# Reading the rotated scan states out with four matmul operands instead of two

**Trace summary.** How to read it: one execution, slowest core, us unless ns; L and a number is a source line. 1 busy time by engine, 2 the same in 40 slices (tenths; PEclk the granted TensorE clock), 3 DMA queues, 4 the chain that set the end, 5 groups by cost and what they waited for, 6 DMA issues and landing times.

```text
span 1438.3 us, 17524 instructions
## 1 busy us (share of the span) xinstructions
PE 1410.7 (98%) x7044; PEld 1175.4 (82%) x7044; DVE 1233.2 (86%) x1273; ACT 884.1 (61%) x805; POOL 43.6 (3%) x51
## 2 busy tenths in 40 slices
PE   8999999999999999999999999999999999999997
PEld 6878999987878788888888888888888888888875
DVE  7986576645885999999999999999999999999997
ACT  4264444323264677777777777777777777777764
POOL 1001000002000200000000000000000000002000
PEclk9999999999999999999999999999999999999999
DMA  9506645541206799999999999999999999999991
GB/s 379 184 29 261 222 177 191 190 161 59 89 1 278 312 418 367 377 400 364 377 401 365 373 387 380 362 385 397 354 377 408 362 379 398 388 364 384 421 365 72
DMA packets 70679, 437.16 MB, mean 304 GB/s; under 512 B 7312, under 2 KB 15536, under 8 KB 20160
## 3 DMA queue, kind: packets, MB, share of 16 engines
q1 hardware_dynamic: 67616, 425.42, 76.6%
q10 hardware_dynamic: 1824, 6.36, 1.1%
q0 software_dynamic: 1152, 4.19, 0.7%
HBM read 424.90 MB, written 11.04 MB: 303 GB/s over the span
## 4 chain that ended last, share of the span: by engine, by line
PE 65%; issue 30%; POOL 2%; DVE 1%; DMA 1%; ACT 1%; SPq 0%; POOLq 0%; DVEq 0%; ACTq 0%
PE bank L915 37%; PE bank L889 18%; PE bank L561 2%; PE bank L948 1%; PE bank L568 1%; POOL RSTD L1363 1%; POOL STAT L1356 1%; PE bank L878 0%; DMA y_scratch<-YE 0%; DMA X<-x 0%; PE bank L846 0%; PE bank L713 0%; POOL YB L1398 0%; DVE WL L1876 0%; PE bank L528 0%
## 5 line engine op out<-in xcount | busy, mean ns | idle before, releaser
L1876 DVE TENSOR_TENSOR WL<-RING,WH 128x2048 fp32r<-128x2048 f32 x335 | 765.7, 2289 | 54.4 <-ACT WH L1269 44.3
L1269 ACT CAST WH<-RING 128x2048 fp32r<-128x2048 f32 x336 | 641.2, 1909 | 255.0 <-PE bank L915 192.2
L915 PE MATMUL bank<-WH,XGH 128*128 128x512 f32 x896 | 360.4, 402 | 0.8 <-DVE WL L1876 0.8
L915 PE MATMUL bank<-WH,XGL 128*128 128x512 f32 x896 | 350.8, 392 | 0.0
L915 PE MATMUL bank<-WL,XGH 128*128 128x512 f32 x896 | 349.2, 390 | 0.0
L915 PEld LDWEIGHTS bank<-WH,XGL 128*128 128x128 f32 x896 | 168.1, 188 | 37.3
L915 PEld LDWEIGHTS bank<-WH,XGH 128*128 128x128 f32 x896 | 168.2, 188 | 32.9 <-DVE WL L1876 1.4
L915 PEld LDWEIGHTS bank<-WL,XGH 128*128 128x128 f32 x896 | 168.7, 188 | 32.2
L889 PE MATMUL bank<-WH,ATH 128*128 128x512 f32 x448 | 138.6, 390 | 0.1
L889 PE MATMUL bank<-WL,ATH 128*128 128x512 f32 x448 | 138.3, 389 | 0.0
L889 PE MATMUL bank<-WH,ATL 128*128 128x512 f32 x448 | 138.2, 389 | 0.0
(11 more groups left out here) (275 smaller groups left out, 1431.1 us busy)
## 6 DMA issues: line engine op xcount, KB each, us to landing
RING<-w_moe SPq DMA_DIRECT2D x336, 1024.0 KB, 6.9
RING<-w_trunk SPq DMA_DIRECT2D x57, 1024.0 KB, 4.9
xg_scratch<-CST SPq DMA_DIRECT2D x8, 512.0 KB, 6.5
XT<-xg_scratch SPq DMA_DIRECT2D x7, 512.0 KB, 7.7
y_scratch<-YE ACTq DMA_DIRECT2D x7, 512.0 KB, 7.5
GB<-g_post ACTq DMA_DIRECT2D x4, 512.0 KB, 4.7
PAR<-params SPq DMA_DIRECT2D x1, 1920.0 KB, 13.9
CST<-consts SPq DMA_DIRECT2D x1, 1032.0 KB, 15.7
```

The costliest lines, as they stand in the source:

```text
L915: t = nc.tensor.matmul(bank[u % 2][0:SLOTS, :], x_[:, kt, :], w_[:, k, :], start=kt == 0 and o == 0, stop=kt == KT - 1 and o == 2)
L1269: nc.scalar.copy(WH[:, (n - 1) % NSPLIT, :], RING[:, (BASE_MOE + n - 1) % NSLOT, :]).then_inc(wh_done, 1)
L1876: TT(WL[:, (n - 1) % NSPLIT, :], RING[:, (BASE_MOE + n - 1) % NSLOT, :], WH[:, (n - 1) % NSPLIT, :].bitcast(F32), ALU.subtract).then_inc(s ...
```

**Old kernel.**

- median of 3 runs: 1440.7 us (1439.27 to 1444.16)
- the profiled execution: 1440.14 us, span 1438.3 us
- TensorE matmul busy: 1410.7 us (98%)
- TensorE weight load busy: 1175.4 us (82%)
- VectorE busy: 1233.2 us (86%), 1273 instructions
- ScalarE busy: 884.1 us (61%)
- granted TensorE clock, mean: 0.994

**Task.**

```python
lam_bar = jnp.exp(lam * dt)
b_bar = ((lam_bar - 1.0) / lam)[:, :, None] * bmat
bu = jnp.einsum('blgh,gph->blgp', uf.astype(jnp.complex64), b_bar)
_, xs = lax.associative_scan(combine, (a, bu), axis=1)      # x[t] = lam_bar * x[t-1] + bu[t]
y = jnp.einsum('blgp,ghp->blgh', xs, cmat).real + d * uf
```

**Modification.** The products with the sine go to a buffer of their own for every tile (the second half of XN for tiles 0, 1, 4 and 5). The two sums are gone. With z the scanned state, turned back it is (zr cos - zi sin, zi cos + zr sin); the read-out now takes the four products as four operands that are summed in PSUM. One more table, the real part of the output matrix with its sign changed, is written to CT[:, 1].

```diff
                 return ZC[:, j % 2, :]
             return XN[:, 0, (j % 2) * 2 * T:(j % 2 + 1) * 2 * T]
 
+        def crossed_of(j):
+
+            if j // 2 % 2:
+                return ZS[:, j % 2, :]
+            return XN[:, 1, (j % 2) * 2 * T:(j % 2 + 1) * 2 * T]
+
+        def read_outs(j):
+
+            z, x = state_of(j), crossed_of(j)
+            return ((CC[:, 0, j, :], z[:, 0:T]), (CC[:, 1, j, :], z[:, T:2 * T]),
+                    (CT[:, 1, j, :], x[:, T:2 * T]), (CC[:, 1, j, :], x[:, 0:T]))
+
 
         x_in = [sem(f"x_in{b}") for b in range(TB)]
         vec_in = sem("vec_in")
...
                 def scan_out(p):
 
                     if p == 0:
-                        pe.wait_ge(tab_ok, l + 1)
-                    pe.wait_ge(xs_done, 8 * l + 2 * p + 2)
+                        pe.wait_ge(tab_ok, 2 * (l + 1))
+                    pe.wait_ge(zr_done, 8 * l + 2 * p + 2)
                     if p == 0:
                         pe.wait_ge(fz_a, 3 * l + 3)
                         pe.wait_ge(fz_v, 4 * l + 1)
-                    for c in range(2):
+                    for n in range(4):
                         for j in (2 * p, 2 * p + 1):
                             r = SCH * (j % 4)
-                            t = nc.tensor.matmul(bank[6][r:r + SCH, (j // 4) * T:(j // 4 + 1) * T], CC[:, c, j, :],
-                                                 state_of(j)[:, c * T:(c + 1) * T], start=c == 0, stop=c == 1)
-                            if c:
+                            w, z = read_outs(j)[n]
+                            t = nc.tensor.matmul(bank[6][r:r + SCH, (j // 4) * T:(j // 4 + 1) * T], w, z,
+                                                 start=n == 0, stop=n == 3)
+                            if n == 3:
                                 t.then_inc(y_done, 1)
 
                 def branch_sum(n, tiles, dst):
...
 
                 if part == 0:
                     if l:
-                        act.wait_ge(tab_ok, l)
+                        act.wait_ge(tab_ok, 2 * l)
                     nc.scalar.activation(SV[:, 0, :], par(l, "log_dt"), ACT.Tanh, scale=1.0 / 16.0).then_inc(trig_a, 1)
                     return
                 if part == 1:
...
                 link(TT(CT[:, 0, :, :], cr, im, ALU.mult))
                 link(TT(CT[:, 1, :, :], ci, re, ALU.mult))
                 link(TT(CT[:, 0, :, :], CT[:, 0, :, :], CT[:, 1, :, :], ALU.add))
+                TS(CT[:, 1, :, :], CC[:, 0, :, :], -1.0, None, ALU.mult).then_inc(tab_ok, 1)
                 TS(CC[:, 1, :, :], CT[:, 0, :, :], -1.0, None, ALU.mult).then_inc(tab_ok, 1)
 
             def scan_tile(l, j):
...
                                                      ALU.mult, ALU.add)
                 t.then_inc(z_done, 1)
                 dve.wait_ge(z_done, 8 * l + j + 1)
-                if j >= 2:
-                    dve.wait_ge(xs_done, 8 * l + j - 1)
                 if j >= 4:
                     dve.wait_ge(y_done, 8 * l + 2 * (j // 2) - 2)
                 z = Z[:, j % 2, :].rearrange("p (c t) -> p c t", c=2)
-                for dst, tab in ((state_of(j), COS), (ZS[:, j % 2, :], SIN)):
+                for dst, tab in ((state_of(j), COS), (crossed_of(j), SIN)):
                     t = TT(dst.rearrange("p (c t) -> p c t", c=2), z,
                            tab[:, j, :].unsqueeze(1).to_broadcast([P, 2, T]), ALU.mult)
                 t.then_inc(zr_done, 1)
-
-            def scan_state(l, j):
-
-                dve.wait_ge(zr_done, 8 * l + j + 1)
-                st = state_of(j)
-                TT(st[:, 0:T], st[:, 0:T], ZS[:, j % 2, T:2 * T], ALU.subtract)
-                TT(st[:, T:2 * T], st[:, T:2 * T], ZS[:, j % 2, 0:T], ALU.add).then_inc(xs_done, 1)
 
             def branch_norm(l, n):
 
...
                     scan_decay(0)
                 scan_tile(l, 0)
                 scan_tile(l, 1)
-                scan_state(l, 0)
-                scan_state(l, 1)
                 if l == 0:
                     dve.wait_ge(par_in, 16)
                     dve.wait_ge(cst_in, 16)
...
                     .then_inc(fz_v, 1)
                 scan_tile(l, 2)
                 scan_tile(l, 3)
-                scan_state(l, 2)
-                scan_state(l, 3)
                 dve.wait_ge(fz_a, 3 * l + 3)
                 dve.wait_ge(fz_v, 4 * l + 1)
                 TT(FG[:, 3, :], FG[:, 3, :], FG[:, 2, :], ALU.subtract).then_inc(fz_v, 1)
...
                 for p in (2, 3):
                     for j in (2 * p, 2 * p + 1):
                         scan_tile(l, j)
-                    for j in (2 * p, 2 * p + 1):
-                        scan_state(l, j)
                 for n in range(4):
                     softmax_max(l, n)
                 dve.wait_ge(y_done, 8 * (l + 1))
```

More of the change, by code:

```diff
@@ L329, in build @@
         zr_done = sem("zr_done")
-        xs_done = sem("xs_done")
         y_done = sem("y_done")
```

**Forecast.** The prediction took TensorE's order of work to bound both mixers, with VectorE's saving lost in waits. Added matmuls cost 7.8 us: 1440.7 + 7.8 = 1448.5 us, range 1445.0 to 1450.5 us.

**Outcome.** The kernel now needs 0.51% more time.

The changed kernel took 1447.7 us (median of 7 runs, 1447.29 to 1450.5), the kernel before 1440.1 us over its own 7 runs. The ratio is 1.0051, 95% interval 1.0037 to 1.0065: slower by half a per cent, some 7.3 us. The profiled execution took 1447.29 us, its span is 1445.5 us, 7.2 us more than before.

The account below looks back on a forecast made before the run.

Parts of the forecast that it names:

- TensorE bounds the mixers, VectorE follows: In both mixers TensorE works without pause; VectorE's saving of some 5.4 us per layer, less 0.29 us, only lengthens its waits.
- The thin margins: In layer 0 VectorE waits only 0.44 us and 0.47 us for TensorE's scores, yet TensorE still sets the pace.
- The forecast's rival: VectorE paces both scans; 5.1 us saved per layer comes through, matmuls hide in its waits: 1430.5 us; faster given 0.04.
- The fourth read-out comes back at the fifth scores: Each layer's fourth read-out adds 0.98 us, paid at the fifth scores, for which VectorE already waits.
- The size of the added term: Four matmuls added to each of four read-outs per layer cost 0.98 us a read-out, 3.9 us a layer, 7.8 us in both.
- The pace: Read-out pairs alternate between two column groups before and after, so added matmuls keep the old pace, 0.98 us a read-out.
- Nothing behind the mixers gives time back or takes any: Behind the mixers, weight slabs are released by TensorE's use of them and shift as a whole; no size of its own.

**Why the prediction was right, and which term was mis-sized.**

The cause of the loss: sixteen matmuls a layer (32 records) were added to TensorE, the engine whose order of work sets the end of both mixers, and the VectorE work that they replace had been covered by VectorE's waits for TensorE. With the matmuls added alone and VectorE's sums kept, the kernel took 1447.47 us against 1440.91 us of the kernel before, the same 0.5% as the whole change (1447.7 us against 1440.1 us); with the sums dropped alone it took 1440.91 us.

- **TensorE bounds the mixers, VectorE follows.** Right. The forecast read it from two things: matmul rows that follow each other with no idle time, and waits on VectorE's side that end with TensorE. After the change VectorE's waits for TensorE grew from 18.0 to 35.1 us over both scans, by its own saving of some 10 us and TensorE's 7 us together. A detail differs: the forecast had VectorE wait for the inputs of tiles 6 and 7, and only tile 6 has a wait.
- **The thin margins.** The forecast's rival said that VectorE, which in layer 0 waited only 0.44 us for the first scores, might really set the pace, so that the change would give 10 us back. It did not: dropping the sums alone moved nothing (ratio 1.000, interval 0.9991 to 1.0010). A margin of 0.44 us ahead of an engine's next input says how far the other engine may speed up before it matters; an engine that already waits gains nothing from less work, however short the wait.
- **The fourth read-out comes back at the fifth scores.** The forecast said that the last read-out of a layer, which stands behind the first scores, is paid at the fifth ones. Right. It is issued behind the first four scores, and VectorE's wait before the fifth grew from 0.47 to 1.35 us and from 0.48 to 1.34 us.
- **The size of the added term.** The step that missed, by a little: the forecast charged each of the eight doubled read-outs the length of a whole one, "0.98 us a read-out, 3.9 us a layer, 7.8 us in both". The eight added records took 0.87 us, 0.109 us each, so 7.0 us in both layers. About 0.11 us of the 0.98 us was not paid again when the read-out doubled. With 7.0 us in its place the sum from 1440.7 us is 1447.7 us. That this is the measured median to the tenth is luck: from the 1440.1 us of all seven runs of the kernel before, the same sum is 1447.1 us.
- **The pace.** The forecast took the pace of the old read-out for the new one, since the two tiles of a pair alternate between two groups of 32 columns before and after. The pace held, and the runs show what it hangs on. With the two tiles read out one after the other, records of one tile stepped by 0.22 us and the kernel took 1456.41 us; with four tiles in turn, 32 records took 1.87 us and the kernel took 1439.08 us. One count fits the read-outs that take turns: the records in one column group times 0.22 us, and about 0.11 us once, which is 0.98 us for four records in each of two groups, 1.85 us for eight in each of two and 1.87 us for eight in each of four. The loss was thus not the price of 32 matmuls but of 32 matmuls with only two 32-column groups in use at a time. The Trainium skill (TensorE: Matmul & The Clock Gate, Part 3: Packing small matmuls) says that small matmuls whose outputs lie in different sets of 32 PSUM partitions run at once, and gives a speedup of 2.38 times for three of them, each with 512 streamed columns. The traces here agree in kind, at 256 streamed columns, with 0.22, 0.109 and 0.058 us per record for one, two and four groups in use (the last with the 0.11 us in it).
- **Nothing behind the mixers gives time back or takes any.** Right: the first expert matmul stands 7.10 us later and the span is 7.2 us longer.

**What to carry to other kernels.**

Work moved from a waiting engine to the one it waits for is paid in full, whatever the exchange rate looks like: here 10 us of VectorE bought nothing and 7 us of TensorE cost 7 us. Price matmuls to be added by the step from one record's start to the next within a group, not by the length of a group of them, which holds a part that is paid once. And where matmuls have narrow outputs, look first at how many column groups take turns: with four in turn the doubled read-out took no more of TensorE's time (1.87 us for four tiles, against 2 x 0.98 us before with half the matmuls). That gain belongs to the order and not to the added operands. The old two operands with four tiles in turn were not run; from 16 such records in four groups in 1.00 us they would take, as an estimate, 1.0 us for four tiles, and by that estimate such a kernel would be faster than all that were run.

**What the runs showed of the hardware.**

A matmul into one group of 32 columns can start before matmuls that the program issued ahead of it into another group. With the two tiles of a read-out issued one after the other, four matmuls (eight records) each, the second tile's first record started at 373.57 us, just behind the fifth record of the first tile at 373.56 us; three records of the first tile were still to come, the next of them at 373.78 us. The two streams then ran side by side, and 16 records took 2.74 us. Sixteen steps of 0.22 us make 3.5 us; and had every record started in the order of issue, the second tile could have begun with the first tile's eighth record at the earliest, and the read-out would have taken fifteen steps, 3.3 us. The Trainium skill (TensorE: Matmul & The Clock Gate, Part 3: Packing small matmuls, "The mechanism") calls the matmuls strictly first in, first out in their starts; these rows differ from that, and the whole read-out's 2.74 us, which does not hang on single records, bears the rows out. How far ahead of its turn a matmul can start was not tried: here it passed three records, one and a half matmuls.

The granted clock in the routing ahead of the experts of layer 1 was 0.76 in the kernel before (14.4 us) and 0.76 in the changed one (14.4 us), but 0.61 with one tile read out after the other (17.4 us for the same 85 records), a swing of 3 us that has nothing to do with the number of matmuls there. In slices of 1 us, the changed kernel's clock stood at 0.50, the lower of the two levels (1.2 GHz), from 466 to 472 us; in the other run it stood there from 473.5 to 486.5 us. In both, TensorE was 71 to 73% busy in the two slices ahead of that window and busy throughout it. Why the low stretch was twice as long in the second run was not followed up. Such a stretch is worth a look before a difference of 0.2% is put down to an edit.
